# Eight-core transformer kernel: nine more weight slots, halved residual and tables, gate/up turned two tiles a visit, norms and store in column halves

## The diff under test

The residual `h` and the rotary tables are stored as two halves of 264 tokens, so that the second half of each is one piece of memory once only near tokens remain. Scratch rows, masks and tables are laid side by side, which gives one area of five weight slots after the first attention; further slots come from both halves of `h` and from the window stage. The ring has 10 + 12 slots instead of 9 + 12, the late slots are 21 instead of 13. The near stages get scratch of their own, and `q_in_tok` (query bias) is loaded beside `rows_in_tok`. The own gate and up tiles are turned two at a time, with four staging buffers. The squares of the own norms, and the final scaling and store, are done in two column halves, the second half stored from ScalarE's queue.

```diff
-RAW_A = 9
+RAW_A = 10
...
-RAW_EARLY, RAW_W, RAW_SWA = 3, 8, 2
-RAW_LATE = RAW_EARLY + RAW_W + RAW_SWA
+RAW_H1, RAW_AREA, RAW_W, RAW_H0, RAW_SWA = 2, 5, 8, 2, 4
+RAW_EARLY = RAW_H1 + RAW_AREA
+RAW_LATE = RAW_EARLY + RAW_W + RAW_H0 + RAW_SWA
 OWN_PAIRS = NF // 2
 HALF_D = D // 2
+TOKEN_SCALE = 1.0 / 32
...
-    for t in tiles:
-        t.jobs.append(dict(what="turn_pair", a=job()))
+    for n, t in enumerate(tiles):
+        t.group = n // 2
+        if n % 2 == 0:
+            at_turn = job()
+        t.turned_by = at_turn
...
-    later = [ring + RAW_EARLY + i for i in range(RAW_W)]
+    later = [ring + RAW_EARLY + i for i in range(RAW_W + RAW_H0)]
     first_round = early + [near_ring[(at_ring + i) % ring] for i in range(ring)] + later
...
-        h = place("h", [P, KD, T], F32)
+        h = place("h", [P, 2, KD, HALF_T], F32)
+        at_h0, at_h1 = cursor[0] - 2 * KD * HALF_T * 4, cursor[0] - KD * HALF_T * 4
...
+        q_in_tok = place("q_in_tok", [P, HALF_D + 2 * ROPE_P], F32, c)
+        end_q = c[0]
+        c = [at_act + NF * OWN * 4]
+        at_act_slot = c[0]
+        raw_swa_act = place("raw_swa_act", [P, 1, D], F32, c)
...
-        tab = place("tab", [P, 4, T], F32)
-        late_slots = [h[:, :, NEAR + i * P:NEAR + (i + 1) * P] for i in range(2)]
-        late_slots.append(tab[:, :, NEAR:NEAR + D // 4])
+        at_tab = cursor[0]
+        tab = place("tab", [P, 2, 4, HALF_T], F32)
+        at_rows = cursor[0]
+        rows = [place(f"row{i}", [P, T], F32) for i in range(4)]
+        g_buf, u_buf, s_buf, p_buf = rows
+        c = [at_rows]
...
+        c = [at_tab + 2 * HALF_T * 4]
+        raw_area = [place(f"raw_area{i}", [P, 1, D], F32, c) for i in range(RAW_AREA)]
...
+        late_slots = [place(f"raw_h1_{i}", [P, 1, D], F32, [at_h1 + i * D * 4]) for i in range(RAW_H1)]
+        late_slots += raw_area
         c = [at_w]
-        late_slots += [place(f"raw_late{i}", [P, 1, D], F32, c)[:, :, :] for i in range(RAW_W)]
+        late_slots += [place(f"raw_late{i}", [P, 1, D], F32, c) for i in range(RAW_W)]
+        late_slots += [place(f"raw_h0_{i}", [P, 1, D], F32, [at_h0 + i * D * 4]) for i in range(RAW_H0)]
         c = [at_pt_swa]
-        late_slots += [place(f"raw_swa{i}", [P, 1, D], F32, c)[:, :, :] for i in range(RAW_SWA)]
+        late_slots += [place(f"raw_swa{i}", [P, 1, D], F32, c) for i in range(2)] + [raw_swa_act, raw_swa_near]
+        late_slots = [slot[:, :, :] for slot in late_slots]
         assert len(late_slots) == RAW_LATE
...
+                    sp.dma_start(q_in_tok[:, :], q_rows).then_inc(q_rows_in, 16)
                     sp.dma_start(rows_in_tok[:, :, :], own_rows).then_inc(own_rows_in, 16)
-                if un["slot"] == RAW_A and un["before"] is None:
-                    sp.wait_ge(o_lo, DH)
-                    sp.wait_ge(m_lo, MH)
-                    sp.dma_start(q_in_tok[:, :], q_rows).then_inc(q_rows_in, 16)
...
-                if i < 2:
+                if i < RAW_H1:
                     sp.wait_ge(xg_lo_ready, KD * 2)
-                elif i < 3:
-                    sp.wait_ge(placed, proj.placed)
+                elif i < RAW_EARLY:
+                    sp.wait_ge(o_lo, DH)
+                    sp.wait_ge(m_lo, MH)
                 elif i < RAW_EARLY + RAW_W:
                     sp.wait_ge(used, v_tile.done_at)
+                elif i < RAW_EARLY + RAW_W + RAW_H0:
+                    sp.wait_ge(xg_lo_ready, KD * 5)
+                    sp.wait_ge(h_staged, 1)
                 else:
...
-            sp.dma_start(out, final[:, :]).then_inc(stored, 16)
-            sp.wait_ge(stored, 16)
+            sp.dma_start(out[:, 0:2 * P], final[:, 0:2 * P]).then_inc(stored, 16)
+            sp.wait_ge(stored, 32)
         @block.tensor
         def _(pe):
...
                 a = st.stats["a"]
-                pe.wait_ge(row_squared, st.stats["squared"])
                 pe.wait_ge(aux_out, a - 1)
-                pe.matmul(aux_ps[a % 2][:, 0, 0:1], pair_sum, tok_sum[:, :], start=True, stop=True
-                          ).then_inc(aux_full, 1)
+                for c in range(2):
+                    pe.wait_ge(row_squared, 2 * st.stats["squared"] - 1 + c)
+                    mm = pe.matmul(aux_ps[a % 2][:, 0, 0:1], pair_sum, tok_sum[:, c:c + 1], start=c == 0, stop=c == 1)
+                mm.then_inc(aux_full, 1)
             def window_attention(st):
...
-            def turn_pair(t):
-                a = t.jobs[0]["a"]
-                pe.wait_ge(tile_out, t.o + 1)
+            def turn_pairs(tiles):
+                a = tiles[0].turned_by
+                pe.wait_ge(tile_out, tiles[-1].o + 1)
                 pe.wait_ge(aux_out, a - 1)
-                for c in range(2):
-                    mm = pe.transpose(aux_ps[a % 2][:, 0, c * P:(c + 1) * P], own_raw[t.o % 2][:, c * P:(c + 1) * P],
-                                      ident)
+                for n, t in enumerate(tiles):
+                    for c in range(2):
+                        mm = pe.transpose(aux_ps[a % 2][:, 0, (2 * n + c) * P:(2 * n + c + 1) * P],
+                                          own_raw[t.o % 4][:, c * P:(c + 1) * P], ident)
                 mm.then_inc(aux_full, 1)
...
-                act.wait_ge(row_ready, ready)
-                act.activation(tok_sq[:, :], h_tok[:, :], ACT.Square, accum_out=tok_sum[:, :]).then_inc(row_squared, 1)
+                for c in range(2):
+                    cols = slice(c * 2 * P, (c + 1) * 2 * P)
+                    act.wait_ge(row_ready, ready + c)
+                    act.activation(tok_sq[:, cols], h_tok[:, cols], ACT.Square, scale=TOKEN_SCALE,
+                                   accum_out=tok_sum[:, c:c + 1]).then_inc(row_squared, 1)
             def window_attention(st):
                 for t, part in zip(st.tiles[0:2], (gl, ul)):
                     lo_part(t, part)
                 act.activation(q_pre[:, :, :].rearrange("p (c h) n -> p h c n", h=2),
-                               h[:, :, OWN0:NEAR].rearrange("p (h c) n -> p h c n", h=2), ACT.Copy
+                               h[:, 0, :, OWN0:NEAR].rearrange("p (h c) n -> p h c n", h=2), ACT.Copy
                                ).then_inc(h_staged, 1)
                 k_tile, v_tile, q_tile = st.tiles
...
                                    scale=rstd[:, 0:1]).then_inc(tile_out, 1)
-                    if n:
-                        gate(n - 1)
-                gate(OWN_PAIRS - 1)
+                    if n and n % 2 == 0:
+                        gate(st.tiles[n - 2:n])
+                gate(st.tiles[-1:])
             splits.upto(-W_SLOTS)
...
         @block.vector
         def _(dve):
...
-                                             op0=ALU.mult, op1=ALU.mult).then_inc(final_ready, 1)
+                    for c in range(2):
+                        cols = slice(c * 2 * P, (c + 1) * 2 * P)
+                        dve.scalar_tensor_tensor(out=final[:, cols], in0=h_tok[:, cols], scalar=rstd[:, 0:1],
+                                                 in1=gain_tok[:, cols], op0=ALU.mult, op1=ALU.mult
+                                                 ).then_inc(final_ready, 1)
         @block.gpsimd
         def _(pool):
             def sum_squares(sq0, near, read):
-                n = NEAR if near else T
+                total, one = (n_square_sum, n_square) if near else (square_sum, square)
                 if read is not None:
                     pool.wait_ge(aux_full, read + 1)
                 for d in range(KD):
                     pool.wait_ge(squared, sq0 + d + 1)
                     if d == 0:
-                        pool.tensor_copy(square_sum[:, 0:n], square[:, 0:n]).then_inc(summed, 1)
+                        pool.tensor_copy(total[:, :], one[:, :]).then_inc(summed, 1)
                     else:
-                        pool.tensor_tensor(square_sum[:, 0:n], square_sum[:, 0:n], square[:, 0:n], ALU.add
+                        pool.tensor_tensor(total[:, :], total[:, :], one[:, :], ALU.add
                                            ).then_inc(summed, 1)
                     pool.wait_ge(summed, sq0 + d + 1)
```

More of the change, by code:

```diff
@@ L369, in build @@
         o_own = place("o_own", [P, KD, OWN], F32, c)
-        own_raw = [place(f"own_raw{i}", [P, 2 * P], F32, c) for i in range(2)]
+        own_raw = [place(f"own_raw{i}", [P, 2 * P], F32, c) for i in range(3)]
         assert c[0] <= end_xg
@@ new lines, in build @@
+        e_buf = [[place(f"e{i}_{j}", [P, T], F32, c) for j in range(2)] for i in range(2)]
+        pre, turned = place("pre", [P, T], F32), place("turned", [P, T], F32)
+        pres = [pre] + rows
+        near_sum = place("near_sum", [P, NEAR], F32)
+        square, square_sum = place("square", [P, T], F32), place("square_sum", [P, T], F32)
+        near_parts = [near_sum, square[:, 0:NEAR]]
+        at_lambdas = cursor[0]
+        rbc_low = dict(ckv=place("rbc_kv", [P, T], F32), cq=place("rbc_q", [P, NEAR], F32))
@@ new lines, in build @@
+        rbc = place("rbc", [P, T], F32)
```

(108 more changed lines are left out.)

88 lines of the change are left out of this document (31 added, 57 removed).

## What the kernel has to compute

```python
for l in range(2):
    h = h + 0.5 * swiglu(rms_norm(h, ffn1_norm[l]), ffn1_w_gate[l], ffn1_w_up[l], ffn1_w_down[l])   # d_ff 2816
    hn = rms_norm(h, mix_norm[l])
    if l == 0:   # 4 heads of differential attention and 4 heads of latent attention, causal
        h = h + ab_mixer(hn, ...)
    else:        # 16 query heads, 2 key heads, window of 128, meta tokens, sinks
        h = h + swa_mixer(hn, ...)
    h = h + 0.5 * swiglu(rms_norm(h, ffn2_norm[l]), ffn2_w_gate[l], ffn2_w_up[l], ffn2_w_down[l])
return rms_norm(h, final_norm)[:, 128:]
```

## Where the time went without the edit

| | |
|---|---|
| profiled execution, its own time | 1046.89 us |
| its span, slowest core (1); all cores | 1045.1 us; 1038.8 to 1045.1 us |
| busy: TensorE / VectorE / ScalarE / GpSimd | 1002.6 / 604.8 / 418.9 / 152.2 us |
| granted TensorE clock, mean of each core | 0.992 to 0.997 |
| HBM read | 167.75 MB |
| DMA share, 880 to 940 us / 940 to 960 / 960 to 980 / 980 to 1000 | 0.83 / 0.94 / 1.00 / 0.99 |
| 44 gate and up units, matmuls of line 929: first and last start | 968.1 and 1011.1 us |
| moved by DMA, 980 to 1000 us | 321 GB/s |
| bias and final gain of the own rows: issued, landed | 930.6 us, after 6.9 us |
| down units in the 8 late slots, issue to landing, median | 20.5 us |

### One profiled run, no edit

The page is one execution under the profiler, slowest core; times in us unless marked ns, Lnnn a source line. Parts: engine busy times, 40 slices in busy tenths (PEclk is TensorE's granted clock), DMA queues, the critical chain, the costliest instruction groups (busy, mean ns, idle before and its releaser), DMA issues.

```text
span 1045.1 us, 17870 instructions; the slowest of 8 cores (1038.8 to 1045.1 us)
## 1 busy us (share of the span) xinstructions
PE 1002.6 (96%) x7346; PEld 933.5 (89%) x7346; DVE 604.8 (58%) x918; ACT 418.9 (40%) x736; POOL 152.2 (15%) x159
## 2 busy tenths in 40 slices
PE   5999999999999999999899999999999999997995
PEld 5999999999999999999767799999999999983651
DVE  5554442344444556455765589879789879874100
ACT  5332331132222223132354566556666556653210
POOL 0000000000000222100001134214325314320000
PEclk9999999999999999999999999999999999999999
DMA  9723333323333323200601299977678778879996
GB/s 282 237 84 100 83 88 95 100 82 101 85 97 85 100 82 87 65 26 26 192 1 41 68 283 336 269 214 232 204 218 225 218 205 237 276 219 286 333 279 233
DMA packets 54705, 169.17 MB, mean 162 GB/s; under 512 B 5472, under 2 KB 15200, under 8 KB 54496
## 3 DMA queue, kind: packets, MB, share of 16 engines
q1 hardware_dynamic: 54624, 168.04, 54.3%
HBM read 167.75 MB, written 0.26 MB: 161 GB/s over the span
## 4 chain that ended last, share of the span: by engine, by line
PE 83%; issue 8%; DVE 6%; ACT 1%; DMA 1%; POOL 0%; SPq 0%; POOLq 0%; DVEq 0%; ACTq 0%
PE tile L645 43%; PE tile L653 21%; PE tile L655 10%; DVE w_lo L1406 2%; PE tile L929 2%; PE aux L870 2%; DMA h<-x_t 1%; DVE xg_near L1416 1%; PE tile L838 1%; PE aux L663 1%; PE aux L858 1%; PE aux L677 1%; DVE neg_max L1647 1%; DVE h L1537 0%; PE aux L789 0%
## 5 line engine op out<-in xcount | busy, mean ns | idle before, releaser
L645 PE MATMUL tile<-xg,w_hi 128*128 128x264 f32 x1760 | 289.6, 287 | 11.7 <-DVE xg L1416 10.6
L1116 ACT ACTIVATE w_hi<-raw 128x1024 fp32r<-128x1024 f32 (+1 forms) x167 | 166.7, 1002 | 317.5 <-PE tile L645 303.9
L645 PEld LDWEIGHTS tile<-xg,w_hi 128*128 128x128 f32 x1760 | 245.8, 190 | 12.4 <-issue 11.3
L1406 DVE TENSOR_TENSOR w_lo<-raw,w_hi 128x1024 fp32r<-128x1024 f32 (+1 forms) x167 | 199.4, 1195 | 35.9 <-ACT w_hi L1116 32.8
L653 PE MATMUL tile<-xg_near,w_hi 128*128 128x416 f32 x720 | 217.4, 367 | 1.3 <-DVE xg_near L1416 1.3
L655 PE MATMUL tile<-xg_near,w_lo 128*128 128x208 f32 x720 | 186.0, 258 | 0.0
L645 PE MATMUL tile<-xg,w_lo 128*128 128x264 f32 x880 | 178.2, 284 | 0.0
L653 PEld LDWEIGHTS tile<-xg_near,w_hi 128*128 128x128 f32 x720 | 134.9, 187 | 2.8 <-DVE xg_near L1416 2.0
L655 PEld LDWEIGHTS tile<-xg_near,w_lo 128*128 128x128 f32 x720 | 137.2, 191 | 0.0
L645 PEld LDWEIGHTS tile<-xg,w_lo 128*128 128x128 f32 x880 | 136.8, 190 | 0.0
L645 PE MATMUL tile<-act_all,w_hi 128*128 128x264 f32 x704 | 113.8, 283 | 0.0
(11 more groups left out here) (265 smaller groups left out, 1096.4 us busy)
## 6 DMA issues: line engine op xcount, KB each, us to landing
raw<-w_gu SPq DMA_DIRECT2D x99, 512.0 KB, 4.8
raw_more<-w_gu SPq DMA_DIRECT2D x62, 512.0 KB, 9.9
raw<-w_dn SPq DMA_DIRECT2D x45, 512.0 KB, 4.8
raw_more<-w_dn SPq DMA_DIRECT2D x32, 512.0 KB, 5.6
raw<-w_ab SPq DMA_DIRECT2D x17, 512.0 KB, 4.1
raw_late<-w_gu SPq DMA_DIRECT2D x10, 512.0 KB, 12.1
raw<-w_abo SPq DMA_DIRECT2D x8, 512.0 KB, 5.8
raw_more<-w_swo SPq DMA_DIRECT2D x8, 512.0 KB, 5.5
```

What stands on the lines that cost most here:

```text
L645: mm = pe.matmul(pair[:, bank, 0:HALF_T], wt, x[:, part, bank * HALF_T:(bank + 1) * HALF_T], start=start and n == 0, stop=stop and n == 2)
L1116: act.activation(hi, raw, ACT.Copy).then_inc(hi_ready, 1)
L1406: dve.tensor_tensor(lo, raw, hi, ALU.subtract).then_inc(lo_ready, 1)
```

## Expected

TensorE was taken to bound the kernel up to about 960 us, weight bytes the last twenty microseconds. Terms of 7.2, 0.5 and 0.7 us summed to -8.4 us; with a little taken off, 1036 us, between 1031 and 1042 us.

## Measured

Change in run time: -0.25%.

The changed kernel takes 1041.84 us in the median, the kernel before 1044.24 us in the same comparison; the ratio is 0.9975 (95% interval 0.9968 to 0.9983). That is 2.4 us, a clear gain and within 2%. The profiled execution of before had 1046.89 us and cores from 1038.8 to 1045.1 us, so it was a long one: 2.65 us above its median.

The account below looks back on a forecast made before the run.

Parts of the forecast that it names:

- What bounds the end: Last twenty microseconds: bound by weight bytes; nine more slots land the last weights some 8 us sooner, then TensorE is the limit.
- The size of that term: Last projection: fourteen units waiting for weights take 0.93 instead of 1.44 us each, counted as 7.2 us gained.
- Halved residual and tables change strides, not operations: nothing: Residual and rotary tables stored as two halves: claimed to change only strides, counted as no time.
- Two tiles turned a visit, 0.5 us: Gate and up stage, 44 units in 43 us: turning two tiles a visit shortens it by perhaps 0.5 us.
- Norm and store in halves, 0.7 us: Kernel end: column halves hide part of the 1.6 us wait for squares and 0.75 us scaling, 0.7 us gained.
- The query bias coming late, the way to slower: Window stage: bias queues behind late weights, stalls it 6 us, giving 1050 us; slower by over 2% had chance 0.02.

## Afterwards

### Why the prediction was right in direction and wrong in size

The forecast was 1036 us, from a sum of -8.4 us with a little taken off; it came to 1041.84 us, 2.4 us less. On the median core, the missing part is mainly the wait in the last projection, counted 2.8 us too large, and a start 1.7 us late, counted as nothing.

- **What bounds the end: right.** The prediction read the last projection of before as waiting for weights that arrive at the rate of the DMA engines. In the changed kernel that wait is gone: the 22 units run at 0.87 us each, the last weights land at 1024.4 us instead of 1034.3 us (8 us sooner were forecast), and TensorE is the limit there. The main cause of the measured gain is this wait taken away. With the old 34 slots in place of 43 in the changed kernel the last weights landed at 1032.3 us, TensorE waited for them again, and the time was 1044.1 us, as good as before. With the three early ones of these 34 cut into strips as well, as they had been, it was 1046.73 us (ratio 1.0015): by the ratios the slots and their shape together give 4.2 us, and the rest of the change costs 1.6 us.
- **The size of that term: wrong.** 7.2 us were counted, as fourteen units at 0.93 instead of 1.44 us, on the slowest core of the profiled execution. That execution was 2.65 us above the median of its kernel and its slowest core had waited the longest: there the stage ran 27.2 us, and against the 19.65 us of after the term would indeed have been 7.6 us. On the median core the stage took 24.05 us, so there the term was 4.4 us. Even this is measured against a long execution: the kernel before with only its tokens laid out otherwise, profiled within 0.2 us of its median, needed 23.0 us for the stage, and against that the term is 3.35 us. The wait differed from core to core (21.6 to 27.2 us for this stage in one execution), and the slowest core of a long execution was the top of that range. (The 0.93 us was misread by a little: the starts of 32 matmuls, four a unit, lie seven and three quarter units apart, which makes 0.90 us.)
- **"Halved residual and tables change strides, not operations: nothing": wrong, in both directions.** At the start, the halved residual is loaded in pieces of 2,112 bytes that lie 8,448 bytes apart in HBM. The median load landed after 10.7 us instead of 9.1 us, and the first down projection began 1.7 us late (0.8 to 1.7 us over the traces of four kernels that load the tokens in this way). Between there and the last stage TensorE waits for no transfer in either kernel, so no such wait took up the delay. Neither the size of the pieces nor their distance did it alone: rows of 2,112 bytes that follow one another, in the kernel before, cost nothing (ratio 0.9997); the kernel before reads 4,224 bytes at a time, 16,896 bytes apart, and its loads landed after those 9.1 us; and the changed kernel with each load's pieces packed together, written to the same two halves, started its first down projection at 144.15 us again and took 1039.81 us, 2.0 us less. The Trainium skill, "DMA: Bandwidth & Descriptors", section "Latency and other measured facts", tells of copies between HBM tensors slowed by row pitches of large powers of two and advises laying tiles out contiguously; the pitch here is smaller and no power of two, and packing still paid, 116 against 129 ns a packet. Why the loads land later stays open in part, as the time of a packet doesn't tell it all: those of 4,224 bytes in the kernel before took 266 ns, 15.9 bytes per ns, no better than the 16.4 of the changed kernel. Toward the end, the halving makes whole slots of what had been strips, with packets of 4,096 instead of 512 bytes (1,024 in the tables). Put back as strips, in the changed kernel with 34 slots, the last weights landed 1.4 us later and the median time rose by 2.2 us. With all 43 slots the weights land 9 us before the last is used, so what the shape is worth there is open.
- **Two tiles turned a visit, 0.5 us: too small.** The stage went from 43.7 to 42.4 us, 1.3 us; with single turns put back it took 43.9 us, the last projection stayed at 19.7 us and the kernel took 1042.97 us, 1.1 us more (0.6 us by the ratios, whose intervals overlap). So some of the gain passes on now that TensorE bounds the end; how much isn't settled.
- **Norm and store in halves, 0.7 us: too large.** From VectorE's first reading of the result to the end of the span 6.1 us became 5.8 us. The halves shorten the squares, but two matmuls instead of one, the mean, the power and the store follow one another as before: TensorE's wait for the squares fell from 1.6 to 1.2 us and its own step rose from 0.38 to 0.69 us.
- **The query bias coming late, the way to slower: did not happen.** It landed 6.6 us after its issue, and VectorE's wait before it is used is 0.51 us in both kernels.
- **A loss that no step had:** between the last down product of the near tokens and the output projection of the window stage lie 29.9 us before and 30.75 us after. The granted clock halves there, on every core, after TensorE has stood idle (0.00 us busy from 950 to 953 us on core 1 before). Before, core 1, and after, core 5 (window, length, busy of matmul, weight load, VectorE, ScalarE and GpSimd, clock, DMA share, GB/s):

```profile
953.00:956.00 3.00, 2.29 (x12) 1.68 (x13) 1.80 (x5) 2.90 (x13) 0.00 (x0) 0.67 0.81 221
956.00:959.00 3.00, 2.92 (x22) 1.98 (x21) 1.18 (x3) 0.67 (x3) 0.00 (x0) 0.76 0.90 243
959.00:962.00 3.00, 3.00 (x18) 1.20 (x16) 0.00 (x0) 0.39 (x1) 0.00 (x0) 1.00 0.99 294
```

```profile
956.00:959.00 3.00, 2.37 (x13) 1.73 (x12) 1.55 (x5) 1.90 (x6) 0.00 (x0) 0.55 0.99 314
959.00:962.00 3.00, 2.92 (x15) 1.77 (x16) 0.56 (x2) 0.65 (x2) 0.00 (x0) 0.50 1.00 362
962.00:965.00 3.00, 3.00 (x16) 1.27 (x14) 0.00 (x0) 0.38 (x1) 0.00 (x0) 0.81 1.02 363
```

The first returns to the full clock by 959 us, the second is at 0.50 through 959 to 962 us: about 3.4 us at 1.2 GHz against 6.8 us. Five of eight cores before had the short form and took 29.6 or 29.7 us for the stretch, three had the long one and took 30.4 to 31.3 us; after, seven had about 6.8 us in all and took 30.2 to 31.3 us. But the kernel before with its rows packed had the short form on two cores only, and the six kernels with the new layout on one to three. Over the executions behind the ratios the mean granted clock of all cores was 0.9946 in the changed kernel, and 0.9941 in the kernel before in the later comparison. So some 0.85 us of the median core went here in these two executions, but the record does not show that the change has a part in it.

In sum, for the median core: +1.7 start, +0.4 to the last down product of the near tokens, +0.85 from there to the output projection, -1.3 turning, -4.4 last projection, -0.3 end, which is -3.05 against -3.15 measured between the medians of the spans. The times moved by 2.4 us, less than these two traces do, since the profiled execution of before was a long one.

### What to carry to other kernels

Size a wait for a shared resource on all cores, not on the slowest core of the one profiled execution, and compare that execution with the median first. When a layout is changed to win room, look at every transfer that fills or drains it: how long the pieces are and how they lie in HBM; a host-side array can be packed in the order of its loads at no cost in device time, here for 2.0 us. A delay before the first product of a kernel that TensorE bounds to the end is not won back later: here 1.95 us at the first down projection were 2.0 us in the time.

### What the runs showed of the hardware

- Pieces of 2,112 bytes, read 8,448 bytes apart in HBM on eight cores at once, took 129 ns a packet, packed by load 116 ns, and as rows that follow one another 119 ns (medians of the cores). The four loads landed after 10.7, 8.6 and 8.9 us in the median. Pieces of 4,224 bytes, 16,896 bytes apart, took 266 ns in the kernel before, and there the loads landed after 9.1 us.
- From 880 us on, with the DMA engines near or at their full share, packets of 512 bytes moved 18.0 bytes per ns (28.4 ns each) and those of 4,096 bytes 20.2 (203 ns each).
- The same stage differed by 5.6 us between the cores of one execution while it waited for weights (21.6 to 27.2 us for the 22 down units), and by 0.1 us once it did not (19.6 to 19.7 us).
